# Expert lookups by token halves on two TensorE column groups, with the gelu and coefficient steps on ScalarE

## The chip, the core and the metric

One core of a Trainium2 chip runs the whole program. The time is the device time of one execution in microseconds (us). All arithmetic is 32-bit floating point.

## What is computed

Two layers of a backbone over three tiles of 128 tokens: one prompt tile (t = 0) and two sample tiles (t = 1, 2). Each layer is a modulated norm, one input projection (1024 to 2560 columns), two kinds of attention (6 + 6 heads) and a short convolution, an output projection, and then the PEER expert retrieval, which the change is about:

```python
q = (xc @ wq).reshape(P_CHUNK, P_HEADS, 2, P_HALF)
sc = jnp.einsum('thcd,hcnd->thcn', q, sub_keys)
s1, i1 = lax.top_k(sc[:, :, 0], P_TOPK)
s2, i2 = lax.top_k(sc[:, :, 1], P_TOPK)
...
top_s, pos = lax.top_k(cand, P_TOPK)
eidx = jnp.take_along_axis(cand_idx, pos, axis=-1)
gate = jax.nn.softmax(top_s, axis=-1)
u = jnp.take(u_tab, eidx, axis=0)
act = jax.nn.gelu(jnp.einsum('thkd,td->thk', u, xc))
vv = jnp.take(v_tab, eidx, axis=0)
return jnp.einsum('thk,thkd->td', gate * act, vv)
```

Every token of a tile looks up 8 heads x 16 experts; each expert is a row u and a row v of 1024 numbers, stored side by side (8 KB). The two layers make 2 x 3 x 128 = 768 steps of 128 rows each, called picks below (`PICKS`).

## The kernel before

Each engine runs one program written out by hand, with semaphores between them. A loop over the 768 picks is the backbone of all of them. Pick n is one expert of one head for the 128 tokens of a tile, one token a partition.

- GpSimd issues one indirect DMA a pick (L656) into `ring`, nine slots (`SLOTS`) of 128 rows of 8 KB. A slot is free for pick n when TensorE has used pick n - 9 (`v_used`).
- VectorE (`dot`, L1406) multiplies the u half with the normed tokens `h2` and sums along the row. For sample tiles the tokens are held in the PSUM tile `ps_tr` (`hold_rows`, L1090). For every two picks (`GROUP`) `polynomial` computes a + 0.044715 a^3 (L1413, L1414) and the product of dot and gate (L1418), ScalarE takes the tanh (L1077), VectorE makes the coefficient (`coefficients`, L1425).
- ScalarE turns each coefficient column into a diagonal matrix of 128 x 128 (`diagonals`, L1084), six buffers (`DIAGS`).
- TensorE multiplies the diagonal with the v half of the slot, twice 512 columns, and sums all 128 picks of a tile in `ps_acc` (`add_rows`, L904). The pair before the current one is added, behind the current pick's dense step. A 32-bit matmul call is two instructions in the trace.
- After 128 picks ScalarE copies the sum (L1094), TensorE broadcasts a modulation row into `ps_acc` (L679) and VectorE adds the result to `x` (`feed`, L1432).
- The search for the experts of a head (`route`, L1355 to L1384, VectorE) runs two heads ahead, spread over 8 picks.

The dense work of the next tiles runs beside the picks: `sides()` gives for each dense stage a range of picks, and `Beside.item(i)` advances each engine's program of that stage by what is due by its weights. The prompt and sample tiles of layer 0 fill picks 0 to 103, 128 to 167 (query projection); layer 1's prompt tile picks 168 to 351; its sample tiles 388 to 487 and 512 to 551. The other picks have nothing beside them. While layer 1's prompt tile is processed, `ps_tr` is taken by the held rows, and it makes do with single buffers in the other PSUM tiles (`tight`).

The modulation (`modulate`, L698) already uses column groups: four products of 32 output rows each, at `tile_position=(0, 32 * j)`.

## Time and profile before

| what | us |
|---|---|
| median of three runs (2680.59 to 2694.96) | 2682.74 |
| the profiled execution | 2686.64 |
| its span | 2684.8 |
| TensorE busy | 2230.6 (83%) |
| VectorE busy | 1793.1 (67%) |
| ScalarE busy | 600.2 (22%) |
| GpSimd busy | 789.9 (29%) |
| moved by DMA | 963.28 MB, mean 359 GB/s |

The span reaches from the first to the last instruction. Busy time of an engine is the time in which at least one of its instructions ran; TensorE overlaps its own instructions, so that single durations add up to more. The granted clock is the share of TensorE's full 2.4 GHz; its other level is 1.2 GHz.

### The profile page before, as it was taken

What the parts mean: (1) busy time and instruction counts of PE and PEld (TensorE: products, weight loads), DVE (VectorE), ACT (ScalarE), POOL (GpSimd) and SP (SyncE); (2) the same over time, 40 slices, a digit from 0 to 9 for tenths busy, and PEclk for the clock granted to TensorE, in tenths of its full rate; (3) what the DMA queues carried; (4) which work ended last, traced back from release to release, by engine and by line L of the source; (5) the groups of instructions that cost most, each with busy time, mean ns of one, the idle gap of its engine ahead of it and who ended that gap; (6) DMA issues with size and microseconds to landing.
All of it is one profiled execution on the core that took longest, in us unless ns stands there. A gap on an engine that the chain in (4) does not pass through costs nothing.

```text
span 2684.8 us, 23465 instructions
## 1 busy us (share of the span) xinstructions
PE 2230.6 (83%) x6452; PEld 1073.4 (40%) x6452; DVE 1793.1 (67%) x5249; ACT 600.2 (22%) x1836; POOL 789.9 (29%) x773
## 2 busy tenths in 40 slices
PE   6777988897899788778887799888889977777776
PEld 2245434444456333333443244444536533232232
DVE  1334467765676677776666757786677777787775
ACT  1222113322122122222211211332212221121111
POOL 0002222222433233322333322222243333333332
PEclk9978998898999998889999999999999999999999
DMA  9948899777999999979999978776899999999997
GB/s 361 387 183 341 308 343 359 263 257 261 389 408 400 394 413 417 395 288 350 416 416 418 417 276 329 265 272 248 323 418 411 404 421 422 421 407 421 416 415 298
DMA packets 188435, 963.28 MB, mean 359 GB/s; under 512 B 15992, under 2 KB 18424, under 8 KB 89232
## 3 DMA queue, kind: packets, MB, share of 16 engines
q0 software_dynamic: 110592, 805.36, 74.7%
q1 hardware_dynamic: 77712, 156.44, 15.9%
q8 instruction: 51, 0.84, 0.1%
q14 instruction: 80, 0.66, 0.1%
HBM read 959.12 MB, written 2.62 MB: 358 GB/s over the span
## 4 chain that ended last, share of the span: by engine, by line
PE 47%; DMA 22%; DVE 21%; issue 5%; ACT 3%; POOL 1%; SPq 0%; DVEq 0%; POOLq 0%; ACTq 0%
PE ps_acc L904 24%; DMA ring<-peer_uv,rows 17%; DVE ring L1406 8%; PE ps_mm L739 7%; PE ps_mm L886 5%; PE ps_mm L858 3%; DMA ring<-ada_w 2%; PE ps_mm L796 2%; POOL ring L656 1%; DMA weights<-w_in 1%; DMA weights<-peer_wq 1%; DMA weights<-ada_w 1%; PE ps_mb L679 1%; DVE poly L1413 1%; ACT poly L1077 1%
## 5 line engine op out<-in xcount | busy, mean ns | idle before, releaser
L904 PE MATMUL ps_acc<-ring,diags 128*128 128x512 f32 x3072 | 1456.2, 624 | 218.2 <-ACT diags L1084 215.2
L656 POOL DMA_INDIRECT ring<-peer_uv,rows x768 | 787.9, 1026 | 1864.6 <-PE ps_acc L904 1515.5
L904 PEld LDWEIGHTS ps_acc<-ring,diags 128*128 128x128 f32 x3072 | 591.5, 199 | 997.7 <-issue 645.9
L1406 DVE CUSTOM_DVE_ANT_0 ring<-ring,ps_tr 128x1024 f32<-128x1024 f32 x512 | 620.7, 1220 | 193.8 <-DMA ring<-peer_uv,rows 162.9
L1406 DVE CUSTOM_DVE_ANT_0 ring<-ring,h 128x1024 f32<-128x1024 f32 x256 | 310.8, 1223 | 44.9 <-DMA ring<-peer_uv,rows 27.2
L1077 ACT ACTIVATE poly<-poly 128x2 f32<-128x2 f32 x384 | 77.6, 202 | 1163.3 <-DVE poly L1414 1163.1
L1084 ACT ACTIVATE diags<-consts,coef 128x128 f32<-128x128 f32 x768 | 265.5, 393 | 115.9 <-DVE coef L1425 113.7
L1425 DVE SCALAR_TENSOR_TENSOR coef<-poly,gated 128x2 f32<-128x2 f32 x384 | 61.9, 161 | 221.5 <-ACT poly L1077 220.0
L886 PE MATMUL ps_mm<-hT,weights 128*128 128x128 f32 (+1 forms) x1024 | 188.4, 341 | 17.6 <-DMA weights<-peer_wq 9.3
L739 PE MATMUL ps_mm<-weights,hT 128*128 128x512 f32 x432 | 191.7, 597 | 12.3 <-DMA weights<-w_in 11.2
L886 PEld LDWEIGHTS ps_mm<-hT,weights 128*128 128x128 f32 x1024 | 167.9, 203 | 54.6 <-issue 32.9
L739 PEld LDWEIGHTS ps_mm<-weights,hT 128*128 128x128 f32 x432 | 82.7, 192 | 116.9 <-issue 115.2
L1418 DVE SCALAR_TENSOR_TENSOR gated<-dots,gate_inv,pair_top 128x2 f32<-128x2 f32 x384 | 83.0, 216 | 1.7
L1255 DVE TENSOR_REDUCE negmax<-ps_mm 128x1 f32<-128x384 f32 (+1 forms) x108 | 47.5, 464 | 39.6 <-PE ps_mm L796 38.7
L1414 DVE SCALAR_TENSOR_TENSOR poly<-poly,dots 128x2 f32<-128x2 f32 x384 | 62.2, 162 | 13.4
L1413 DVE SCALAR_TENSOR_TENSOR poly<-dots 128x2 f32<-128x2 f32 x384 | 61.7, 161 | 13.3
L858 PE MATMUL ps_mm<-weights,hT 128*128 128x512 f32 x160 | 70.3, 592 | 0.0
L1009 ACT ACTIVATE scores<-ps_mm,negmax 128x384 f32<-128x384 f32 (+1 forms) x108 | 54.4, 508 | 49.6 <-DVE negmax L1255 48.2
L1406 DVE DVE_READ_ACCUMULATOR2_ANT dots<- 128x1 f32 x768 | 63.3, 82 | 0.0
L1333 DVE TENSOR_TENSOR merged<-merged,ps_mb 128x512 f32<-128x512 f32 x12 | 8.2, 687 | 79.2 <-ACT merged L1039 79.2
L796 PE MATMUL ps_mm<-h,scores 32*128 32x384 f32 (+1 forms) x144 | 49.3, 543 | 11.1 <-ACT scores L1009 7.5
L1062 ACT ACTIVATE proj<-ps_mm 128x128 f32<-128x128 f32 (+1 forms) x64 | 20.8, 325 | 167.4 <-PE ps_mm L886 167.2
(201 smaller groups left out, 1498.4 us busy)
## 6 DMA issues: line engine op xcount, KB each, us to landing
weights<-w_in SPq DMA_DIRECT2D x17, 2048.0 KB, 15.8
weights<-peer_wq SPq DMA_DIRECT2D x16, 2048.0 KB, 18.7
weights<-ada_w SPq DMA_DIRECT2D x14, 2048.0 KB, 13.1
ring<-ada_w SPq DMA_DIRECT2D x10, 2048.0 KB, 16.6
ring<-peer_uv,rows POOLq DMA_INDIRECT x768, 12.0
weights<-w_out SPq DMA_DIRECT2D x6, 2048.0 KB, 21.6
ring<-w_in SPq DMA_DIRECT2D x3, 2048.0 KB, 20.0
ring<-w_out SPq DMA_DIRECT2D x2, 2048.0 KB, 16.2
```

Of the source, the lines that this page charges most:

```text
L656: pool.indirect_dma_start(ring[:, n % SLOTS, :], None, peer_uv1 if n >= PICKS // 2 else peer_uv0, bass.IndirectOffsetOnAxis(ap=picks, axis ...
L739: last = pe.matmul(mm(i), hT[:, k, j * P:(j + 1) * P], w[:, k, :], start=(k == 0), stop=(k == KC - 1))
L796: pe.matmul(scores_at(l, tiles, g, nk * P), q, k, start=True, stop=True, tile_position=(lo, 0)).then_inc(score_mm, 1)
L858: pe.matmul(mm(i), hT[:, k, j * P:(j + 1) * P], w[:, k, :], start=(k == 0), stop=(k == KC - 1))
L886: last = pe.matmul(mm(i, nt * P), w[:, k, (i % 4) * P:(i % 4 + 1) * P], hT[:, k, 0:nt * P], start=(k == 0), stop=(k == KC - 1))
L904: last = pe.matmul(ps_acc[:, b * NB:(b + 1) * NB], diags[:, n % DIAGS, :], ring[:, n % SLOTS, DM + b * NB:DM + (b + 1) * NB], start=(i == ...
L1077: act.activation(some, some, ACT.Tanh, scale=GELU_B).then_inc(tanh_ready, 1)
L1084: act.activation(diags[:, n % DIAGS, :], ident, ACT.Copy, scale=of_head(coef, n)).then_inc(diag_ready, 1)
L1406: dve.tensor_tensor_reduce(row, row, h, 1.0, 0.0, ALU.mult, ALU.add, of_head(dots, n)).then_inc(u_used, 1)
L1413: step.after(dve.scalar_tensor_tensor(out=some, in0=a, scalar=GELU_A, in1=a, op0=ALU.mult, op1=ALU.mult))
L1414: dve.scalar_tensor_tensor(out=some, in0=some, scalar=1.0, in1=a, op0=ALU.add, op1=ALU.mult).then_inc(poly_ready, 1)
L1418: step.after(dve.scalar_tensor_tensor(out=of_head(gated, n, GROUP), in0=a, scalar=gate_inv[:, head % 2:head % 2 + 1], in1=gates_of(head)[: ...
```

## The change

A pick now covers 64 tokens (half n % 2 of the tile) with two experts each: partition p and partition 64 + p belong to the same token. `h_twice` holds both halves of the tokens twice, one below the other, in SBUF. Expert numbers and gates are brought into that order by small copies on ScalarE (`spread`), 64 partitions x 8 columns each. The diagonal becomes a 128 x 64 matrix, two unit matrices on top of each other times the coefficient column, so that the product also adds the two experts of a token. Picks 2g and 2g + 1 go to columns 0 to 63 and 64 to 127 of the array, and so to the two halves of `ps_acc`.

The gelu is computed on ScalarE: VectorE's dot carries the factor sqrt(2/pi), Square gives the polynomial's second power, Tanh takes the dot as scale and as bias, one operation a pick, and Identity the gated dot as scale and bias. VectorE multiplies dot and gate (`gate_products`) and scales the gates once a head. `SLOTS` goes from 9 to 8, and the single-buffer cases of layer 1's prompt tile go. On ScalarE the whole chain stands ahead of the dense step of its pick.

```diff
-SLOTS = 9
+SLOTS = 8
...
-        diags = sb("diags", [P, DIAGS, P])
+        diags = sb("diags", [P, DIAGS, HALF])
...
+        h_twice = sb("h_twice", [P, 2, DM])
...
-        def scores_at(l, tiles, g, n):
-            return mm(0, n) if tight(l, tiles) else mm(g, n)
+        def scores_at(g, n):
+            return mm(g, n)
...
-            def add_rows(n):
+            def add_pair(g):
+                n = g * GROUP
...
-                pe.wait_ge(diag_ready, n + 1)
+                pe.wait_ge(diag_ready, n + GROUP)
                 for b in range(2):
-                    last = pe.matmul(ps_acc[:, b * NB:(b + 1) * NB], diags[:, n % DIAGS, :],
-                                     ring[:, n % SLOTS, DM + b * NB:DM + (b + 1) * NB], start=(i == 0), stop=(i == TILE - 1))
-                last.then_inc(v_used, 1)
+                    for j in range(2):
+                        last = pe.matmul(ps_acc[HALF * j:HALF * (j + 1), b * NB:(b + 1) * NB], diags[:, (n + j) % DIAGS, :],
+                                         ring[:, (n + j) % SLOTS, DM + b * NB:DM + (b + 1) * NB],
+                                         start=(i == 0), stop=(i == TILE - GROUP), tile_position=(0, HALF * j))
+                        if b:
+                            last.then_inc(v_used, 1)
...
-            def gelu_tanh(g):
-                act.wait_ge(poly_ready, g + 1)
-                some = of_head(poly, g * GROUP, GROUP)
-                act.activation(some, some, ACT.Tanh, scale=GELU_B).then_inc(tanh_ready, 1)
-
             def diagonals(g):
-                act.wait_ge(coef_ready, g + 1)
-                for n in range(g * GROUP, (g + 1) * GROUP):
-                    if n >= DIAGS:
-                        act.wait_ge(v_used, n - DIAGS + 1)
-                    act.activation(diags[:, n % DIAGS, :], ident, ACT.Copy, scale=of_head(coef, n)).then_inc(diag_ready, 1)
+                n = g * GROUP
+                act.wait_ge(gated_ready, g + 1)
+                step.after(act.activation(of_head(poly, n, GROUP), of_head(dots, n, GROUP), ACT.Square, scale=GELU_A ** 0.5 / GELU_B))
+                for k in range(n, n + GROUP):
+                    a, t = of_head(dots, k), of_head(poly, k)
+                    last = act.activation(t, t, ACT.Tanh, scale=a, bias=a)
+                step.after(last)
+                for k in range(n, n + GROUP):
+                    gate = of_head(gated, k)
+                    last = act.activation(of_head(coef, k), of_head(poly, k), ACT.Identity, scale=gate, bias=gate)
+                step.after(last)
+                for k in range(n, n + GROUP):
+                    if k >= DIAGS:
+                        act.wait_ge(v_used, k - DIAGS + 1)
+                    act.activation(diags[:, k % DIAGS, :], pair_ident, ACT.Copy, scale=of_head(coef, k)).then_inc(diag_ready, 1)
...
             def hold_rows(tau):
-                act.wait_ge(u_used, (tau if tau - 1 in SAMPLES else 0) * TILE)
-                act.wait_ge(h_ready, nth(tau // T, S_TILES, 2, 2 * len(S_TILES) - 1))
-                act.activation(ps_tr[:], h2[:, tau % T, :], ACT.Copy).then_inc(h_held, 1)
+                tiles = S_TILES if tau % T else P_TILES
+                act.wait_ge(u_used, tau * TILE)
+                act.wait_ge(h_ready, nth(tau // T, tiles, 2, 2 * len(tiles) - 1))
+                for half in range(2):
+                    for q in range(2):
+                        act.activation(h_twice[HALF * q:HALF * (q + 1), half, :], h2[HALF * half:HALF * (half + 1), tau % T, :],
+                                       ACT.Copy).then_inc(h_held, 1)
...
+            def spread(to, tokens, ready):
+                for half in range(2):
+                    for q in range(2):
+                        act.activation(to[HALF * q:HALF * (q + 1), half:TOPK:2],
+                                       tokens[HALF * half:HALF * (half + 1), q * PER_HALF:(q + 1) * PER_HALF],
+                                       ACT.Copy).then_inc(ready, 1)
...
-                dve.tensor_tensor_reduce(row, row, h, 1.0, 0.0, ALU.mult, ALU.add, of_head(dots, n)).then_inc(u_used, 1)
+                dve.tensor_tensor_reduce(row, row, h_twice[:, half, :], GELU_B, 0.0, ALU.mult, ALU.add, of_head(dots, n)).then_inc(u_used, 1)
-
-            def polynomial(g):
+            def gate_products(g):
                 n = g * GROUP
...
-                step.after(dve.scalar_tensor_tensor(out=some, in0=a, scalar=GELU_A, in1=a, op0=ALU.mult, op1=ALU.mult))
-                dve.scalar_tensor_tensor(out=some, in0=some, scalar=1.0, in1=a, op0=ALU.add, op1=ALU.mult).then_inc(poly_ready, 1)
...
+                dve.tensor_tensor(of_head(gated, n, GROUP), of_head(dots, n, GROUP), of_head(gates, n, GROUP),
+                                  ALU.mult).then_inc(gated_ready, 1)
```

How the order moves is seen at three places. ScalarE, among the attention heads of a sample tile in layer 1 (`L1009` and, in the changed kernel, `L1005` are the exponentials of a head, `L1017` and `L1013` the copies of its transposed weights), before:

```order
L1009 ACTIVATE scores,rowsum<-ps_mm,negmax 128x384
L1077 ACTIVATE poly<-poly 128x2
L1017 ACTIVATE scores<-ps_tr 128x384
L1009 ACTIVATE scores,rowsum<-ps_mm,negmax 128x384
L1084 ACTIVATE diags<-consts,coef 128x128 x2
L1017 ACTIVATE scores<-ps_tr 128x384
```

and now:

```order
L1005 ACTIVATE scores,rowsum<-ps_mm,negmax 128x384
L1074 ACTIVATE poly<-dots 128x2
L1077 ACTIVATE poly<-poly,dots 128x1 x2
L1081 ACTIVATE coef<-poly,gated 128x1 x2
L1086 ACTIVATE diags<-consts,coef 128x64 x2
L1013 ACTIVATE scores<-ps_tr 128x384
L1005 ACTIVATE scores,rowsum<-ps_mm,negmax 128x384
```

The copy and the exponentials of a head stood between tanh and diagonals; they now stand behind the whole chain of seven operations.

TensorE at the same heads (`L796`, then `L794`, are the scores, `L904`, then `L902`, the lookups), before:

```order
L796 MATMUL ps_mm<-h,scores 128x384 x2
L807 MATMUL ps_tr<-consts,scores 128x128 x3
L822 MATMUL ps_mb<-proj,scores 128x64 x2
L822 MATMUL ps_mb<-scores 128x64
L904 MATMUL ps_acc<-ring,diags 128x512 x4
```

and now:

```order
L794 MATMUL ps_mm<-h,scores 128x384 x2
L805 MATMUL ps_tr<-consts,scores 128x128 x3
L820 MATMUL ps_mb<-proj,scores 128x64 x2
L820 MATMUL ps_mb<-scores 128x64
L902 MATMUL ps_acc<-ring,diags 64x512 x4
```

The order and the number of calls stay; the four calls of a pair write 64 partitions each.

VectorE in a stretch of lookups alone, before:

```order
L1406 ISA ring,dots<-ring,ps_tr 128x1024
L1406 ISA dots 128x1
L1413 SCALAR_TENSOR_TENSOR poly<-dots 128x2
L1414 SCALAR_TENSOR_TENSOR poly<-poly,dots 128x2
L1418 SCALAR_TENSOR_TENSOR gated<-dots,gate_inv,pair_top 128x2
L1425 SCALAR_TENSOR_TENSOR coef<-poly,gated 128x2
L1406 ISA ring,dots<-ring,ps_tr 128x1024
```

and now:

```order
L1429 ISA ring,dots<-ring,h_twice 128x1024
L1429 ISA dots 128x1
L1437 TENSOR_TENSOR gated<-dots,gates 128x2
L1429 ISA ring,dots<-ring,h_twice 128x1024
L1429 ISA dots 128x1
```

Of four small operations behind each second dot one is left, and VectorE no longer waits for ScalarE between two pairs.

## Rows read from the trace of the kernel before

**Rows 1.** The page's first part: busy time of each engine

```profile
PE 2230.6 (83%) x6452; PEld 1073.4 (40%) x6452; DVE 1793.1 (67%) x5249; ACT 600.2 (22%) x1836; POOL 789.9 (29%) x773
```

**Rows 2.** Windows: us, busy us (x instructions) of each engine, PEclk, DMA share, GB/s

```profile
100.00:200.00 100.00, 68.98 (x348) 37.91 (x349) 31.26 (x99) 19.50 (x58) 0.29 (x1) 0.81 0.69 255
...
208.00:694.00 486.00, 421.62 (x1372) 214.23 (x1373) 293.75 (x813) 123.00 (x345) 120.08 (x101) 0.92 0.82 305
...
868.00:1439.00 571.00, 467.75 (x1276) 222.16 (x1274) 402.17 (x1222) 126.05 (x411) 177.66 (x187) 0.93 0.96 388
...
1538.00:1953.00 415.00, 374.08 (x1122) 189.73 (x1121) 280.75 (x784) 116.33 (x321) 113.04 (x98) 0.95 0.77 289
...
2016.00:2127.00 111.00, 109.86 (x374) 67.02 (x373) 78.26 (x233) 28.10 (x93) 35.44 (x39) 1.00 1.01 409
2127.00:2668.00 541.00, 416.56 (x870) 166.11 (x869) 417.71 (x1255) 101.47 (x348) 202.98 (x212) 0.96 1.00 413
```

**Rows 3.** Waits from 1538 to 1953 us: engine, line, releaser: us, times, longest

```profile
POOL ring L656 <- PE ps_acc L904: 276.1, 59, 13.1
```

**Rows 4.** The chain that ended last, one pair of lookups: start us, us, what

```profile
1556.92 3.44 PE ps_acc L904 x8
```

**Rows 5.** L698 from 29.5 to 33.5 us: timeline, then duration ns min/median/max

```profile
29.59 3.38 PE L698 MATMUL ps_acc<-ring,condT 128*32 128x512 f32 x16 [3.47 <-DMA ring<-ada_w]
L698 PE MATMUL ps_acc<-ring,condT x16: 794/1058/1063, 29.6 to 32.2; 128*32 128x512 f32 x16
```

**Rows 6.** Windows of L904 alone: us, TensorE busy, weight loads busy

```profile
208.00:694.00 486.00, 189.75 (x398) 77.75 (x399) 0.92 0.82 305
...
868.00:1439.00 571.00, 357.28 (x742) 145.46 (x740) 0.93 0.96 388
...
1538.00:1953.00 415.00, 180.63 (x390) 74.75 (x390) 0.95 0.77 289
```

**Rows 7.** The page's groups, VectorE: line, op, out<-in xcount | busy us, mean ns

```profile
L1406 DVE CUSTOM_DVE_ANT_0 ring<-ring,ps_tr 128x1024 f32<-128x1024 f32 x512 | 620.7, 1220 | 193.8 <-DMA ring<-peer_uv,rows 162.9
L1406 DVE CUSTOM_DVE_ANT_0 ring<-ring,h 128x1024 f32<-128x1024 f32 x256 | 310.8, 1223 | 44.9 <-DMA ring<-peer_uv,rows 27.2
...
L1418 DVE SCALAR_TENSOR_TENSOR gated<-dots,gate_inv,pair_top 128x2 f32<-128x2 f32 x384 | 83.0, 216 | 1.7
...
L1414 DVE SCALAR_TENSOR_TENSOR poly<-poly,dots 128x2 f32<-128x2 f32 x384 | 62.2, 162 | 13.4
```

**Rows 8.** Groups of ScalarE by form

```profile
L1084 ACT ACTIVATE diags<-consts,coef 128x128 f32<-128x128 f32 x768 | 265.5, 393 | 115.9 <-DVE coef L1425 113.7 <-PE ps_acc L904 2.1
L1077 ACT ACTIVATE poly<-poly 128x2 f32<-128x2 f32 x384 | 77.6, 202 | 1163.3 <-DVE poly L1414 1163.1
...
L1090 ACT ACTIVATE ps_tr<-h 128x1024 f32<-128x1024 f32 x4 | 4.0, 1006 | 0.0
...
L945 ACT ACTIVATE rstd<-sumsq,consts 128x2 f32<-128x2 f32 x4 | 1.2, 296 | 0.0
```

**Rows 9.** The chain that ended last, from a dot to its matmuls

```profile
2313.71 1.22 DVE ring L1406
...
2316.32 2.00 PE ps_acc L904 x4
```

**Rows 10.** The page's DMA issues: engine, op, xcount, us to landing

```profile
ring<-peer_uv,rows POOLq DMA_INDIRECT x768, 12.0
```

**Rows 11.** A tile's end: timeline of GpSimd, then windows

```profile
2361.30 0.94 POOL L656 DMA_INDIRECT ring<-peer_uv,rows  x1 [6.36 <-PE ps_acc L904]
...
2350.00:2360.00 10.00, 6.08 (x15) 2.30 (x14) 7.11 (x15) 1.87 (x5) 1.87 (x2) 1.00 1.01 419
2360.00:2370.00 10.00, 9.99 (x24) 4.17 (x23) 8.98 (x28) 2.98 (x11) 4.68 (x5) 1.00 0.88 323
```

**Rows 12.** Timeline of TensorE, lookups and then scores on 64 rows

```profile
519.13 3.17 PE L904 MATMUL ps_acc<-ring,diags 128*128 128x512 f32 x7
522.23 0.91 PE L796 MATMUL ps_mm<-h,scores 64*128 64x384 f32 x2
```

More of the change, by code:

```diff
@@ L54 @@
 QROWS = P // QUADS
+HALF = P // 2
+PER_HALF = TOPK // 2
 GROUP = 2
@@ L521, in group_nth, with held @@
             return (l * 2 + (tiles == S_TILES)) * per + i + 1
-        def held(tau):
-            return tau // T * len(S_TILES) + tau % T
+        def held(tau, half):
+            return tau * 4 + half * 2 + 2
         def slot_nth(l, tiles, i):
@@ L772, in dense_stages @@
                         pe.matmul(ps_mb[:, 0:CW], shift(1 - P), w_.conv_u[:, 0, :], start=False, stop=True)
-                    last = pe.matmul(conv_up(l, tiles), up, w_.conv_u[:, j, :], start=True, stop=(t != 1))
+                    last = pe.matmul(conv_up, up, w_.conv_u[:, j, :], start=True, stop=(t != 1))
                     if t == 1:
-                        last = pe.matmul(conv_up(l, tiles), shift(P - 1), w_.conv_u[:, 1, :],
+                        last = pe.matmul(conv_up, shift(P - 1), w_.conv_u[:, 1, :],
                                          start=False, stop=True)
@@ L795, in scores @@
                             k = w_.kT[lo:lo + n, c, :, :].rearrange("p j n -> p (j n)")
-                            pe.matmul(scores_at(l, tiles, g, nk * P), q, k, start=True, stop=True, tile_position=(lo, 0)).then_inc(score_mm, 1)
+                            pe.matmul(scores_at(g, nk * P), q, k, start=True, stop=True, tile_position=(lo, 0)).then_inc(score_mm, 1)
                     def transpose_probs(head):
@@ L828, in dense_stages @@
                     for head in range(HEADS):
-                        if head + 1 < HEADS and not tight(l, tiles):
+                        if head + 1 < HEADS:
                             scores(head + 1)
@@ L832, in dense_stages @@
                             transpose_probs(head - 1)
-                        if head + 1 < HEADS and tight(l, tiles):
-                            scores(head + 1)
                         if head >= 2:
@@ L910, in gate_sum_rows @@
                 broadcast(ps_acc[:], tau // T, tau % T, GATE2).then_inc(gate2_bc, 1)
-            def add_group(g):
-                for k in range(GROUP):
-                    add_rows(g * GROUP + k)
             for which in FIRST:
@@ L1008, in exps @@
                                 act.wait_ge(mix_ready, nth(l, tiles, B_HEADS, j * B_HEADS + head - 2 - A_HEADS))
-                            act.activation(w_.probs[:, probs_slot(head, second), 0:nk * P], scores_at(l, tiles, g, nk * P), ACT.Exp, bias=negmax[:, u:u + 1],
+                            act.activation(w_.probs[:, probs_slot(head, second), 0:nk * P], scores_at(g, nk * P), ACT.Exp, bias=negmax[:, u:u + 1],
                                            accum_out=rowsum[:, u:u + 1]).then_inc(exp_ready, 1)
@@ L1092, in copy_sum, with spread_gates @@
+            def spread_gates(n):
+                act.wait_ge(gate_scaled, n + 1)
+                spread(gates[:, n % 2, :], gates_of(n), gates_ready)
             def copy_sum(tau):
@@ L1100, in _ @@
             side = Beside(programs)
+            for n in range(AHEAD):
+                spread_rows(n)
             gate_exps(0)
+            spread_gates(0)
             for i in range(PICKS):
                 tau, j = i // TILE, i % TILE
[L1104 removed]
+                if j == 0:
                     hold_rows(tau)
                 if i % GROUP == GROUP - 1:
[L1107 removed]
+                    diagonals(i // GROUP)
                 side.item(i)
+                if i % TOPK == 1 and AHEAD <= i // TOPK + 1 < ALL_HEADS:
+                    spread_rows(i // TOPK + 1)
                 if i % TOPK == 4 and i // TOPK + 1 < ALL_HEADS:
                     gate_exps(i // TOPK + 1)
[L1111 to L1112 removed]
+                if i % TOPK == 9 and i // TOPK + 1 < ALL_HEADS:
+                    spread_gates(i // TOPK + 1)
                 if tau and j == FEED_AT - 1:
                     copy_sum(tau - 1)
[L1115 to L1116 removed]
             copy_sum(DEPTH * T - 1)
@@ L1456, in _ @@
                     gate_top(head + 1)
+                if k == 7 and head + 1 < ALL_HEADS:
+                    gate_scale(head + 1)
                 dot(i)
                 if i % GROUP == GROUP - 1:
-                    polynomial(i // GROUP)
+                    gate_products(i // GROUP)
                 side.item(i)
-                if i % GROUP == GROUP - 1:
-                    coefficients(i // GROUP)
                 if i >= TILE and i % TILE == FEED_AT:
```

109 lines of the change are left out of this document (48 added, 61 removed).

## Prediction

> **What bounds the kernel now.** I read the profile's totals first, then the table of stages, then the waits inside single stages, then rows of single operations. The totals [rows 1] give TensorE 2230.6 us of 2684.8 (83%), VectorE 67%, ScalarE 22%; an average says nothing of what ends last in a stage, so the stage table decides [rows 2]. Its stretches follow the lookups ("picks") that VectorE's products had reached. Three kinds of stage come out.
>
> - Lookups alone (2127 to 2668 us, picks 552 to 767, and short stretches like it): 413 GB/s, DMA share 1.00, 541 / 215 = 2.52 us a pick. The gathers move without a pause: this is DMA's own pace, and TensorE, 77% busy, is not the limit.
> - Lookups beside little dense work (868 to 1439, 2016 to 2127 and its twin in layer 0, 758 to 868): 388 and 409 GB/s, close to that pace.
> - Lookups beside a layer's two sample tiles (208 to 694, call it A, 104 picks; 1538 to 1953, call it D, 100 picks): only 305 and 289 GB/s, with TensorE busy 421.6 of 486 us and 374.1 of 415. The gathers wait for slots that TensorE frees, 276.1 us in D alone [rows 3]. These are TensorE's stages.
>
> So 901 us are TensorE's, the rest is the memory's or the start's (208 us before the first product, which the change hardly touches).
>
> **The change, part by part.**
>
> *TensorE.* Before, a pair of picks is four calls of 512 columns, eight instructions, 3.44 us at the full clock, one after another [rows 4]. The change keeps four calls and eight instructions, but sends pick n to columns 0 to 63 of the array and pick n+1 to columns 64 to 127. Whether two groups run together is shown by the modulation, the one step of before with column groups: 16 instructions of 512 columns on four groups took 3.38 us at the 1.2 GHz level, while one lasted 1.058 us by the median [rows 5]. One after another, at the 2 x 0.43 us that 512 columns take at that level (twice the 3.44 / 8 of the full clock), they would take 13.8 us. Four groups truly run as four. Two groups should give 1.72 us a pair. The lookups' TensorE time [rows 6] halves: in A from 189.8 to 94.9 us, in D from 180.6 to 90.3, in 868 to 1439 (call it C) from 357.3 to 178.6. The busy sums become 421.6 - 94.9 = 327 in A, 374.1 - 90.3 = 284 in D, 467.8 - 178.6 = 289 in C.
>
> *VectorE.* Each pair loses two polynomial steps and the coefficient step, 162 ns each (the row of one, the others alike) [rows 7], and the three-operand gate becomes a plain product: I take 161 for 216. That is 0.54 us a pair: 28 us in A, leaving 266; 27 in D, leaving 254. Scaled gates add 48 small steps, some 8 us in all. The dot itself reads the held rows from SBUF where it read PSUM for four of six tiles; it cost 1220 and 1223 ns by either way, so nothing.
>
> *ScalarE.* A pair costs 0.20 (tanh) + 0.69 (two diagonals) = 0.89 us now. Afterwards: one Square (0.20), two Tanh and two Identity that take both scale and bias from a column, two diagonals of half the width. No row has both operands as columns. Lower bound: 0.20 each. Upper: an operation with one such operand took 296 against tanh's 202 without [rows 8], so 0.09 each, two make 0.39; I take that, overlapped as the diagonals are, 0.70 for two. Half a diagonal: 393 less 64 of its 128 columns, about 0.34, two make 0.60. Sum 0.20 + 0.70 + 0.70 + 0.60 = 2.2 us, and about 0.25 for three hand-overs by semaphore on its own results. It is 1.3 us busy more a pair (bounds 0.5 and 1.5), 500 us in all. Spreads of rows and gates: eight copies a head of 8 columns at 0.20, 1.6 x 48 = 77 us. Holding the rows: four copies of 1.006 us at each of six tile starts, for one at four. ScalarE ends near 600 + 500 + 77 + 20 = 1200 us, 45 to 48%, in D at 116 + 65 + 10 = 191 of 415. It is not the bound by its sum. But it now does its whole chain of 2.4 us before the dense step of the same pick, where before the dense step lay between tanh and diagonals; queued behind it are the exponentials of the attention heads, for which TensorE waits.
>
> *The hand-over of a pair.* Without dense work the chain went from a dot's end at 2314.93 to the first matmul at 2316.32, 1.4 us [rows 9]. Now it holds one product (0.2), Square, two Tanh, two Identity, both diagonals (TensorE waits for the pair) and their hops: about 2.7, 1.3 longer. TensorE then frees both slots after 1.7 us, where it took 1.7 and 3.4: the second slot comes 0.4 sooner, the first 1.3 later, which at 2.52 us a pick is a fifth of a slot on average.
>
> *Eight slots for nine.* A gather takes 12.0 us from issue to landing [rows 10] and one is issued each 2.52 us, so 4.8 of the nine are under way. One fewer, and that fifth, leave near 3.6. That the engines can go on with less is shown at the end of a tile: no gather was issued in the 6.36 us ahead of 2361.30, some two and a half picks' time, and they still moved 419 GB/s to 2360; only the next 10 us show a dip to 323 [rows 11]. I take nothing for steady lookups; the bounds are a gain or loss of 1%, 6 us a way.
>
> *The tile ends.* That dip cost (419 - 323) / 419 x 10 = 2.3 us. After the change ScalarE makes two copies (2.0 us) before the first dot of a tile and four (4.0) before its first chain, which pushes the copy of the sum, the broadcast and the feed back by 3 us, with 2.5 us less in slots. I take 3 us more at each of five ends, 15 (bounds 0 and 5.5 each, 28).
>
> *PSUM.* The held rows leave ps_tr, so layer 1's prompt tile (in C) gets its double buffers back. C moves 388 GB/s x 571 = 222 MB, which at 420 is 528 us: at most 43 us to win.
>
> **The sum.** At 420 GB/s, A's 305 x 486 = 148 MB need 353 us and D's 289 x 415 = 120 MB need 286. In both TensorE (327, 284) and VectorE (266, 254) now stand close below. Three engines that near each other, coupled in order, don't reach the floor. Before, the top engine ran at 421.6 / 486 = 0.87 and 0.90; in C DMA ran at 528 / 571 = 0.92. I take 0.85 in A and 0.83 in D, where ScalarE's chain is queued among the heads: 415 and 345, gains of 71 and 70. C at 0.96 is 550, gain 21. The two short stages are at 409 of 420 GB/s or little below: 5 together. Less 15 for the tile ends: 71 + 70 + 21 + 5 - 15 = 152. The profiled execution took 2686.6 us (span 2684.8), so 2535; the median of the runs is 4 us below it. **I predict 2530 us.** With every stage at the floor and no loss it is 2687 - 133 - 129 - 43 - 9 = 2373, the least the traffic allows.
>
> **The rule on drains.** Rows first: the attention's scores already run on a part of the array's rows, and the first of them, on 64, started at 522.23, before the last of the seven lookup matmuls on all rows had ended at 522.30 [rows 12]. Nothing was drained there, and the sum has no term for it. The mechanism that would change it: each pair switches the array to half columns and back, and each switch waits for what is under way. A matmul lasts 592 ns by the rows and the next starts after 430, so a switch would cost 0.16, two a pair 0.32: 17 us in A, 16 in D, covered elsewhere, and 2563 in all. The Trainium skill, "TensorEngine Tiling (Array Packing)", section Key Properties, says that changing the tiling mode drains the engine, and by it the time would be 2563; those rows, of row groups, do not agree, and no row shows column groups beside full ones closely.
>
> **Rivals.**
> 1. *Nearer the floor.* If TensorE's slack lets the others run on, A and D reach 0.95 of the DMA pace (372, 301), C 0.98 (539), tile ends 10: 114 + 114 + 32 + 5 - 10 = 255, so 2428. For it: C reached 0.92 while single-buffered. Against: VectorE at 266 of 372. Chance 0.15.
> 2. *Drains at each switch*, as above: 2563, chance 0.12.
> 3. *ScalarE bounds the attention.* 24 heads fall in some 30 picks of A and of D; each takes 0.58 to 1.2 of exponential, 0.2 of accumulator reading and 0.48 of copy, 40 us together, and 15 chains of 2.45 add 37, in a part that at DMA's pace would last 80. With semaphore hops that leaves no room: half of A's and D's gain goes, 80 + 70 less: 2600 to 2620. Chance 0.18.
> 4. *The clock falls: slower.* The low level is granted after idle stretches: 100 to 200 us, with TensorE 69% busy, got 0.81 of full speed, the lookups alone at 77% got 0.96 [rows 2]. With half the lookup work gone, TensorE idles more. Its 327 us in A grow by the share s of time at 1.2 GHz; at s = 0.49 they fill the 486 us, in D at 0.46. Beyond that it is slower: at s = 0.6, 523 and 454, 76 us lost, 21 won in C, 15 at the ends: near 2755. Against: a TensorE that becomes the bound is busy, and then gets the full clock. Chance 0.04. The Trainium skill, "TensorE: Matmul & The Clock Gate", section on HAM oscillation, tells of the fallback by idle gaps; the trace agrees that the level falls after them.
> 5. *The two groups don't overlap.* Then TensorE's sums stay, ScalarE's chain and the tile ends are added: 2686 + 15 + 15 = 2715. The modulation speaks against it [rows 5]. Chance 0.03.
>
> **How the numbers follow.** Forecast 0.48, rivals 0.15, 0.12, 0.18, 0.04, 0.03. The range runs from just below rival 1 to just above rival 3: 2420 to 2640. A measurement of this kernel tells 0.5%, 13 us, from no change. Faster by more: all cases but 4 and 5 and a little of 3, 0.90; within 0.5%: 0.04; slower 0.06.
>
> **What would show it.** Right: eight lookup matmuls in about 1.72 us; TensorE near 1500 us busy (more at the low level), VectorE near 1610, ScalarE near 1200; D and A at 340 to 360 GB/s; lookups alone still at 2.5 us a pick, with a somewhat lower granted clock that costs nothing. Wrong: a gather stage below 410 GB/s (the slots), TensorE waiting for exponentials in the heads (rival 3), a clock under 0.7 in A or D (rival 4), eight matmuls in 3.4 us at the full clock (rival 5).

## The result, and the profile after

The changed kernel takes 2648.2 us (median of 4 runs, 2643.4 to 2650.0) against 2682.7 of the kernel before in the same session: a ratio of 0.986, 95% interval 0.983 to 0.989. It is faster, by 34 us where 152 were forecast, and the time lies 8 us above the range. The first lines of its page:

```profile
span 2645.3 us, 23982 instructions
...
PE 1826.4 (69%) x6452; PEld 728.3 (28%) x6452; DVE 1636.9 (62%) x4145; ACT 1161.7 (44%) x3776; POOL 899.1 (34%) x773
```

TensorE gave up 404 us of busy time [rows 1], VectorE 156, ScalarE took on 562. The same stages as in [rows 2], by windows of the changed kernel (us, busy us of each engine, clock, DMA share, GB/s):

```profile
213.00:662.00 449.00, 370.00 (x1418) 173.11 (x1418) 272.28 (x662) 198.73 (x607) 115.89 (x101) 0.87 0.85 323
...
845.00:1410.00 565.00, 360.65 (x1262) 135.32 (x1262) 364.60 (x957) 255.82 (x871) 213.21 (x184) 0.79 0.97 392
...
1514.00:1896.00 382.00, 317.43 (x1118) 145.95 (x1115) 261.65 (x643) 186.75 (x566) 109.30 (x98) 0.89 0.82 314
...
1967.00:2079.00 112.00, 85.65 (x364) 48.72 (x360) 69.79 (x175) 55.43 (x189) 42.52 (x39) 0.94 0.93 381
2079.00:2628.00 549.00, 308.84 (x866) 68.47 (x868) 373.57 (x946) 254.67 (x882) 258.34 (x211) 0.76 0.99 410
```

Since all kernels here keep the order of picks, their times can be laid side by side: us between the starts of VectorE's products of the named picks, in the profiled executions. The last two columns are runs told of below: e10 makes the lookups light on every engine, e11 is the fastest version.

| picks | before | changed | e10 | e11 |
|---|---|---|---|---|
| 0 to 104 (A) | 485.6 | 448.8 | 411.0 | 437.7 |
| 104 to 128 | 63.8 | 68.7 | 65.1 | 64.0 |
| 128 to 168 | 110.8 | 114.2 | 111.0 | 114.1 |
| 168 to 352 (C) | 570.8 | 565.1 | 541.1 | 554.0 |
| 352 to 388 | 98.3 | 104.2 | 97.3 | 101.3 |
| 388 to 488 (D) | 415.8 | 382.1 | 351.4 | 378.9 |
| 488 to 512 | 63.0 | 70.5 | 64.9 | 63.6 |
| 512 to 552 | 110.8 | 112.6 | 110.4 | 113.1 |
| 552 to 767 | 541.4 | 548.9 | 542.0 | 543.5 |

A and D gave 36.8 + 33.7 = 70.5 us, half of the 141 forecast. C gave 6 of 21. And the six other stretches lost 31 us together where 10 were forecast (a gain of 5, a loss of 15), most of it in those that hold a tile's end.

The costliest groups (line, engine, out<-in xcount | busy us, mean ns | idle before, releaser):

```profile
L654 POOL DMA_INDIRECT ring<-peer_uv,rows x768 | 897.1, 1168 | 1717.9 <-PE ps_acc L902 1295.5
L902 PE MATMUL ps_acc<-ring,diags 128*64 128x512 f32 x3072 | 974.8, 770 | 520.9 <-ACT diags L1086 517.2
...
L1077 ACT ACTIVATE poly<-poly,dots 128x1 f32<-128x1 f32 x768 | 255.3, 379 | 12.7
L1081 ACT ACTIVATE coef<-poly,gated 128x1 f32<-128x1 f32 x768 | 255.2, 379 | 12.7
L1086 ACT ACTIVATE diags<-consts,coef 128x64 f32<-128x64 f32 x768 | 225.3, 340 | 12.4
```

The lookups' matmuls went from 1456.2 us busy to 974.8, not to half; a Tanh or an Identity with two column operands takes 379 ns (0.39 was taken), half a diagonal 340 (0.34).

What a pair costs among dense work is in the timeline of TensorE in D (start, us, what):

```profile
1599.61 1.46 PE L902 MATMUL ps_acc<-ring,diags 128*64 128x512 f32 x6
...
1601.00 7.13 PE L737 MATMUL ps_mm<-weights,hT 128*128 128x512 f32 x16
...
1608.06 1.94 PE L902 MATMUL ps_acc<-ring,diags 128*64 128x512 f32 x8
...
1609.93 6.28 PE L737 MATMUL ps_mm<-weights,hT 128*128 128x512 f32 x14
```

From 1608.06 to 1609.93 eight matmuls took 1.87 us, where 1.72 was forecast: the two groups run together. But 0.15 is over, and the sixteen dense ones before them took 7.06 where the same step took 6.87 before. It is no accident of this place: of those that the trace has whole and at the full clock, all 15 pairs ahead of such a dense step took 1.87, and all 19 dense steps ahead of a pair 7.06. The chain that ended last has the dense step in both kernels, first before (a projection step), then changed:

```profile
1570.65 6.87 PE ps_mm L739 x16
```

```profile
1535.11 7.06 PE ps_mm L737 x16
```

So going to half columns and back costs 0.15 + 0.19 = 0.34 us a pair, close to the 0.32 at which rival 2 priced the drain. The rule in the Trainium skill, "TensorEngine Tiling (Array Packing)", section Key Properties, that a change of the tiling mode drains the engine, agrees with it.

The rows of before had shown it too, and the prediction misread them. In [rows 12] it compared the start of the scores with the end of the last lookup, but ends of matmuls are modelled. By the starts, the seven lookups took 522.23 - 519.13 = 3.10 us up to the scores on 64 rows, and seven steps of 0.43 are 3.01: the change to row groups cost 0.09 us. A change to or from half columns makes the same step 0.09 longer; the rest of the 0.34 lies in the first steps behind each change.

### The profile page after: what moved, and what is told of

It reads as the page before. It is cut to its first block, busy times and chain, and to the rows that moved or that the text cites. A ratio compares the mean times of both kernels' runs of the same rounds, so it can differ in the third digit from the quotient of the medians.

```text
span 2645.3 us, 23982 instructions
## 1 busy us (share of the span) xinstructions
PE 1826.4 (69%) x6452; PEld 728.3 (28%) x6452; DVE 1636.9 (62%) x4145; ACT 1161.7 (44%) x3776; POOL 899.1 (34%) x773
## 4 chain that ended last, share of the span: by engine, by line
PE 32%; DMA 31%; DVE 16%; ACT 10%; issue 7%; POOL 3%; SPq 0%; DVEq 0%; POOLq 0%; ACTq 0%
DMA ring<-peer_uv,rows 25%; PE ps_acc L902 13%; DVE ring L1429 7%; PE ps_mm L737 6%; POOL ring L654 3%; PE ps_mm L882 3%; PE ps_mm L854 3%; ACT poly L1077 2%; DMA ring<-ada_w 2%; ACT diags L1086 2%; ACT coef L1081 1%; DMA weights<-w_in 1%; DMA weights<-ada_w 1%; DMA weights<-peer_wq 1%; PE ps_mm L794 1%
## 5 line engine op out<-in xcount | busy, mean ns | idle before, releaser
L654 POOL DMA_INDIRECT ring<-peer_uv,rows x768 | 897.1, 1168 | 1717.9 <-PE ps_acc L902 1295.5
L902 PE MATMUL ps_acc<-ring,diags 128*64 128x512 f32 x3072 | 974.8, 770 | 520.9 <-ACT diags L1086 517.2
L1429 DVE CUSTOM_DVE_ANT_0 ring<-ring,h_twice 128x1024 f32<-128x1024 f32 x768 | 939.1, 1225 | 570.0 <-DMA ring<-peer_uv,rows 517.3
L902 PEld LDWEIGHTS ps_acc<-ring,diags 128*64 128x64 f32 x3072 | 226.2, 163 | 1153.4 <-ACT diags L1086 783.4
L1074 ACT ACTIVATE poly<-dots 128x2 f32<-128x2 f32 x384 | 77.8, 203 | 901.4 <-DVE gated L1437 900.4
L1077 ACT ACTIVATE poly<-poly,dots 128x1 f32<-128x1 f32 x768 | 255.3, 379 | 12.7
L1081 ACT ACTIVATE coef<-poly,gated 128x1 f32<-128x1 f32 x768 | 255.2, 379 | 12.7
L1086 ACT ACTIVATE diags<-consts,coef 128x64 f32<-128x64 f32 x768 | 225.3, 340 | 12.4
L1437 DVE TENSOR_TENSOR gated<-dots,gates 128x2 f32<-128x2 f32 x384 | 61.9, 161 | 13.3
L794 PE MATMUL ps_mm<-h,scores 32*128 32x384 f32 (+1 forms) x144 | 56.0, 588 | 18.0 <-ACT scores L1005 14.0
L1429 DVE DVE_READ_ACCUMULATOR2_ANT dots<- 128x1 f32 x768 | 63.6, 83 | 0.0
L1005 ACT ACTIVATE scores<-ps_mm,negmax 128x384 f32<-128x384 f32 (+1 forms) x108 | 54.0, 504 | 20.1 <-DVE negmax L1280 19.6
L1013 ACT ACTIVATE scores<-ps_tr 128x384 f32<-128x384 f32 (+1 forms) x72 | 29.3, 408 | 65.0 <-PE ps_tr L805 64.9
L820 PE MATMUL ps_mb<-proj,scores 128*128 128x64 f32 x240 | 41.7, 295 | 17.1 <-ACT scores L1013 17.0
```

The lines of the kernel that those rows point to most:

```text
L654: pool.indirect_dma_start(ring[:, n % SLOTS, :], None, peer_uv1 if n >= PICKS // 2 else peer_uv0, bass.IndirectOffsetOnAxis(ap=picks, axis ...
L794: pe.matmul(scores_at(g, nk * P), q, k, start=True, stop=True, tile_position=(lo, 0)).then_inc(score_mm, 1)
L902: last = pe.matmul(ps_acc[HALF * j:HALF * (j + 1), b * NB:(b + 1) * NB], diags[:, (n + j) % DIAGS, :], ring[:, (n + j) % SLOTS, DM + b * N ...
L1074: step.after(act.activation(of_head(poly, n, GROUP), of_head(dots, n, GROUP), ACT.Square, scale=GELU_A ** 0.5 / GELU_B))
L1077: last = act.activation(t, t, ACT.Tanh, scale=a, bias=a)
L1081: last = act.activation(of_head(coef, k), of_head(poly, k), ACT.Identity, scale=gate, bias=gate)
```

## The experiments

Four theories of the missing gain: the ninth slot; ScalarE's chain ahead of the dense step; TensorE still the limit, at a lower clock; the dense stages' own chain of hand-overs, which no relief of the lookups shortens. The tile ends are a fifth matter. Ratios are to the kernel before, run on the same chip, with 95% intervals. The changed kernel, at 0.986 (0.983 to 0.989), was measured beside the kernel before only, so a difference between it and a run below carries some 10 us of uncertainty.

**e1_before_8slots.** The kernel before, with one slot less.

```diff
-SLOTS = 9
+SLOTS = 8
```

> The kernel before with eight slots in place of nine, nothing else. Theory 'slots' (the ninth slot was what the dense stages lived on, and its loss takes the missing gain of 70 us in the two sample stages): in a sample stage a slot's round of 37.8 us over 9 gives 4.2 us a pick, over 8 it would give 4.7, so the whole would be 60 to 100 us slower, near 2760. Theory 'TensorE still bounds' (its work per pick sets the pace, the slots only wait longer for it): under 15 us slower, the rest of it at the five tile ends.

2702.4 us, ratio 1.005 (1.004 to 1.007): 15 us slower. In its profiled execution, at 2709.6 us, A took 10.9 of the difference, C 7.2 and D 1.9. The slot was worth half a per cent in the old kernel. It did not carry D; "slots" falls as the main cause. In the changed kernel the slot was not tried alone.

**e2_old_gelu.** Halves and column groups, with the gelu and its order as before.

```diff
-                step.after(act.activation(of_head(poly, n, GROUP), of_head(dots, n, GROUP), ACT.Square, scale=GELU_A ** 0.5 / GELU_B))
...
+                act.activation(some, some, ACT.Tanh, scale=GELU_B).then_inc(tanh_ready, 1)
...
+                step.after(dve.scalar_tensor_tensor(out=some, in0=a, scalar=GELU_A, in1=a, op0=ALU.mult, op1=ALU.mult))
+                dve.scalar_tensor_tensor(out=some, in0=some, scalar=1.0, in1=a, op0=ALU.add, op1=ALU.mult).then_inc(poly_ready, 1)
...
+                dve.scalar_tensor_tensor(out=of_head(coef, n, GROUP), in0=of_head(poly, n, GROUP), scalar=1.0,
+                                         in1=of_head(gated, n, GROUP), op0=ALU.add, op1=ALU.mult).then_inc(coef_ready, 1)
```

> The changed kernel with the gelu as before: polynomial and coefficient on VectorE, one tanh a pair on ScalarE, diagonals behind the dense step; halves, column groups, eight slots and held rows stay. Theory 'ScalarE chain' (seven operations ahead of the dense step hold up the heads and the tile ends): 2570 to 2600, A and D each 20 to 35 us shorter. Rival 'TensorE and its clock bound A and D': within 10 us of the changed kernel's 2648 or slower, since VectorE takes back 0.5 us a pair, about 200 us of work.

2649.4 us, ratio 0.986 (0.984 to 0.989), A 452.5, D 385.8, where the theory of ScalarE's chain wanted 2570 to 2600. The gelu on ScalarE, in the place where the change has it, is worth nothing; what VectorE gains, the longer chain most likely takes, as the next run suggests. The halves with their column groups give the same time without it.

**e3_chain_split.** Only the place of the chain's second half on ScalarE.

```diff
+                    tanhs(i // GROUP)
+                side.item(i)
+                if i % GROUP == GROUP - 1:
                     diagonals(i // GROUP)
-                side.item(i)
```

> The changed kernel, only that on ScalarE Square and Tanh stand ahead of the dense step of their pick and Identity and the diagonals behind it, as tanh and diagonals stood before. Theory 'ScalarE chain': some half of what the old gelu gives back, 10 to 30 us faster than 2648. Rival: no difference, or slower by up to 15 us, as the diagonals come later and TensorE holds the slots longer.

2631.8 us, ratio 0.979 (0.976 to 0.982), 16 us under the changed kernel: A 438.0 for 448.8, D 379.9 for 382.1. Rival 3 is true in kind, and small. With its chain in this place the gelu on ScalarE is worth some 16 us.

**e4_half_columns.** Half the lookups' matmuls, save for the first and last pair of each tile: the sums of the second 512 columns are left out.

```diff
-                for b in range(2):
+                both = i == 0 or i == TILE - GROUP
+                for b in range(2 if both else 1):
```

> The changed kernel with the lookups' second 512 columns left out, save for the first and last pair of each tile: half the lookups' TensorE work is not done, everything else is. If TensorE's time bounds A and D (its busy share is 82 and 83% there at clocks of 0.87 and 0.89), both get 30 to 50 us shorter, and the whole is near 2570, or less is won if the clock falls with it. If the chains on ScalarE and VectorE or the ring bound them, under 15 us in all.

2641.0 us, ratio 0.983 (0.980 to 0.986), within the noise of the changed kernel. A 448.8 and D 380.9, as there. The window of D in e4, all instructions, then D of the changed kernel with L902 alone, then e4's lookups alone:

```profile
1506.00:1887.00 381.00, 301.35 (x936) 146.40 (x932) 262.02 (x645) 188.88 (x574) 112.60 (x102) 0.80 0.82 315
```

```profile
1514.00:1896.00 382.00, 104.96 (x388) 26.27 (x384) 0.89 0.82 314
```

```profile
1508.00:1889.00 381.00, 67.12 (x204) 12.01 (x204) 0.80 0.82 317
```

The lookups were busy 38 us less, the rest of TensorE 301 - 67 = 234 where it was 317 - 105 = 212: 22 more for the same dense work, as the granted clock went from 0.89 to 0.80. More than half of the lookup work taken off TensorE is given back in slower dense matmuls, so this run relieved TensorE by 16 us in D and not by 38. It can't tell whether TensorE has stopped to count there, or whether dense matmuls that take longer stand in the way of the gain.

**e5_no_hold.** The rows of a tile copied once only.

```diff
-                if j == 0:
+                if i == 0:
                     hold_rows(tau)
...
-                if n % TILE < 2:
+                if n < 2:
                     dve.wait_ge(h_held, held(n // TILE, half))
```

> The changed kernel with the four copies of a tile's rows made only for the first tile; the five later sets of copies and the waits for them are left out, so the later products use the first tile's rows. Theory 'tile ends' (the copies and what queues behind them cost some 6 us at each of five ends): 20 to 30 us faster than 2648. Rival 'the ends are long by the sum's copy, the broadcast and the feed alone': under 8 us.

The later products use the first tile's rows. 2621.8 us, ratio 0.975 (0.972 to 0.979): 26 us, as the theory of the tile ends said. At the end at pick 640 the changed kernel shows, by GpSimd's timeline and the windows:

```profile
2322.35 1.48 POOL L654 DMA_INDIRECT ring<-peer_uv,rows  x1 [12.79 <-PE ps_acc L902]
```

```profile
2310.00:2320.00 10.00, 5.54 (x9) 1.79 (x11) 3.20 (x5) 2.92 (x9) 0.00 (x0) 0.50 0.59 245
2320.00:2330.00 10.00, 7.08 (x30) 1.69 (x26) 7.76 (x21) 6.62 (x23) 5.80 (x6) 0.95 0.54 188
```

No gather for 12.8 us, where it was 6.4, and DMA down for 20: (420 - 245) / 42 + (420 - 188) / 42 = 9.7 us lost, where [rows 11] gave 2.3.

**e7_dot_quarter.** VectorE's products over 256 of 1024 columns, three quarters left out.

```diff
-                dve.tensor_tensor_reduce(row, row, h_twice[:, half, :], GELU_B, 0.0, ALU.mult, ALU.add, of_head(dots, n)).then_inc(u_used, 1)
+                row = row[:, 0:DM // 4]
+                dve.tensor_tensor_reduce(row, row, h_twice[:, half, 0:DM // 4], GELU_B, 0.0, ALU.mult, ALU.add, of_head(dots, n)).then_inc(u_used, 1)
```

> The changed kernel with each of VectorE's products over the first 256 of 1024 columns; three quarters of the product are left out. It takes some 0.8 us a pick, 80 us in A and in D, off VectorE. If VectorE's share in front of the dense steps holds A and D, each gets 30 to 60 us shorter and the whole is near 2570. If the dense stage's own chain through TensorE, ScalarE and back holds them, under 10 us each.

2581.5 us, ratio 0.962 (0.959 to 0.966). 80 us less for VectorE in each gives 24 in A (425.2) and 19 in D (362.8), between the two expectations: the stages shrink by a quarter to a third of what VectorE's products shrink.

**e8_zero_columns.** Four more calls a pair with weights of zero, which makes TensorE about as long at a pair as before.

```diff
+                if 0 < i < TILE - GROUP:
+                    for b in range(2):
+                        for j in range(2):
+                            pe.matmul(ps_acc[HALF * j:HALF * (j + 1), b * NB:(b + 1) * NB], zeros[:, 0:HALF],
+                                      mods[:, 0, 0:NB], start=False, stop=False, tile_position=(0, HALF * j))
```

> The changed kernel with four more calls a pair on the same two column groups, with a stationary of zeros, so the sums are unchanged: TensorE is as long at a pair as in the kernel before. If TensorE's free time is what A and D gained, they go back to near 480 and 415 us, the whole to near 2710. If the clock takes with one hand what the free time gives (full-clock share up to 0.95 again, dense matmuls shorter), A and D grow by under 25 us each, the whole is 2660 to 2690. Lookups alone stay at 2.5 us a pick by either.

2741.5 us, ratio 1.021 (1.017 to 1.024). A 496.6, D 429.3. Its windows of D and of the lookups alone:

```profile
1563.00:1992.00 429.00, 391.91 (x1522) 168.45 (x1522) 261.77 (x642) 190.18 (x575) 111.18 (x100) 0.94 0.75 282
2174.00:2723.00 549.00, 404.58 (x1722) 118.87 (x1720) 373.22 (x945) 254.61 (x882) 266.23 (x213) 0.97 0.99 410
```

Some 75 us more of TensorE in D cost 47 there. That is more than either expectation had ("near 2710" for the whole), and the kernel is slower than the one before: TensorE is busy 392 us in D, and was 374. So the column groups are what pays: 93 us of the kernel's time against this version. The rest of the change (eight slots, chain, ends, the drains) costs some 55, since 2741 stands against 2686. In the lookups alone the extra work costs nothing, and the clock is 0.97 instead of 0.76. In D it is 0.94 instead of 0.89, and by the trace the dense work on TensorE takes 201 us instead of 212.

**e9_lookups_first.** The split chain, and on TensorE the pair ahead of the dense step.

```diff
-                side.item(i)
                 if i % GROUP == GROUP - 1 and i // GROUP >= LATE_GROUPS:
                     add_pair(i // GROUP - LATE_GROUPS)
+                side.item(i)
```

> The split chain on ScalarE (2631.8), and on TensorE the pair of lookups ahead of the dense step in place of behind it. Slots come free one dense step sooner, each dense step starts up to 1.7 us later. If the ring (slots held while a dense step of 7 us runs) holds A and D: 10 to 30 us faster than 2632. If the dense chain holds them: the same or up to 15 us slower.

2734.2 us, ratio 1.016 (1.011 to 1.022): 102 us slower than e3, with A at 492.4 and D at 423.3.

```profile
1564.00:1987.00 423.00, 329.95 (x1106) 142.79 (x1105) 261.63 (x644) 183.66 (x562) 108.92 (x98) 0.87 0.75 282
```

TensorE is busy 330 of 423 us, not full, and yet D is 43 us longer, with hardly more work. The waits of TensorE in D say why; first e9, then the same row of e3:

```profile
PE ps_acc L902 <- ACT diags L1090: 60.7, 29, 6.4
```

```profile
PE ps_acc L902 <- ACT diags L1090: 4.1, 4, 2.2
```

Where the pair stands ahead of the dense step, TensorE stops at the pair's diagonals, and the dense step stops with it. The expectation's "up to 15 us" had left this wait out. So the run shows that D is held by when its dense steps start, not by TensorE's work alone. It doesn't show how long the dense chain is by itself, since it put a wait of 61 us into it.

**e10_light_lookups.** e4 and e7 together, and on ScalarE the diagonals alone.

```diff
-                step.after(act.activation(of_head(poly, n, GROUP), of_head(dots, n, GROUP), ACT.Square, scale=GELU_A ** 0.5 / GELU_B))
...
-                    act.activation(diags[:, k % DIAGS, :], pair_ident, ACT.Copy, scale=of_head(coef, k)).then_inc(diag_ready, 1)
+                    act.activation(diags[:, k % DIAGS, :], pair_ident, ACT.Copy, scale=of_head(gated, k)).then_inc(diag_ready, 1)
```

> The changed kernel with the lookups light on every engine: a quarter of each product's columns on VectorE, half the columns on TensorE, and Square, Tanh and Identity left out on ScalarE (the gated dot is the coefficient). Gathers and dense work stay. What A and D still take is close to the dense stages' own chain. If that chain holds them (its steps wait for each other whatever the lookups do), they stay above 400 and 340 us, far over the 353 and 286 of the traffic. If the lookups' load, spread over three engines, holds them, they fall near 370 and 310.

2526.5 us, ratio 0.940 (0.939 to 0.942), A 411.0 and D 351.4.

```profile
1439.00:1790.00 351.00, 296.15 (x928) 145.16 (x928) 182.88 (x643) 111.05 (x318) 95.25 (x98) 0.82 0.87 341
```

VectorE is 52% and ScalarE 32% busy, and D still takes 351 us, 65 over what its traffic needs and longer than the 345 that I forecast for the full work. So the traffic alone is not the floor here. But the run doesn't leave the dense chain alone, for two reasons. First, TensorE is as busy as in the changed kernel, 296 of 351 us, or 0.84 of D for 0.83. The lookups alone are 63 of it:

```profile
1439.00:1790.00 351.00, 63.41 (x196) 11.63 (x196) 0.82 0.87 341
```

The dense work takes the other 233 us. It took 212 in the changed kernel and 193 in the kernel before, at granted clocks of 0.82, 0.89 and 0.95. Second, memory stands in D's chain. The wait of VectorE for gathers in D, which was 3.8 us before, and the longest pieces of the chain that ended last:

```profile
DVE ring L1422 <- DMA ring<-peer_uv,rows: 78.4, 39, 7.6
```

```profile
1489.50 22.24 DMA weights<-w_in
...
1563.87 13.45 DMA ring<-peer_uv,rows
...
1777.69 16.02 DMA ring<-peer_uv,rows
```

Transfers make up a fifth of D's chain here and none of it in the kernel before. The changed kernel has one of 30 us, a block of weights for the query projection; TensorE itself stood idle for only the last 4.9 us of it:

```profile
1860.21 30.05 DMA weights<-peer_wq
```

So 411 and 351 us are what A and D take with light lookups, at a lower clock and with the gathers still there. No run shows what they would take at the old clock, or with the weights fetched earlier.

**e11_early_hold.** The split chain of e3, and the copies of the next tile's rows ahead of the last pair's chain.

```diff
-                act.wait_ge(u_used, tau * TILE)
...
                 for half in range(2):
+                    if tau:
+                        act.wait_ge(u_used, tau * TILE - 1 + half)
...
-                if j == 0:
-                    hold_rows(tau)
+                if i == 0:
+                    hold_rows(0)
+                if j == TILE - 1 and tau + 1 < DEPTH * T:
+                    hold_rows(tau + 1)
```

> The split chain (2631.8), with a tile's rows copied ahead of the chain of the last pair before it, the first half as soon as the last but one product is done. Each tile end should lose 2 to 4 us of its 6: 8 to 18 us faster than 2632, so 2614 to 2624. If the ends are held by the sum's way through ScalarE, TensorE and VectorE: 0 to 5 us.

2601.4 us (2598.7 to 2609.3), ratio 0.969 (0.967 to 0.971): 30 us under e3 by the times and 26 by the ratios, about what the copies cost in e5, and the fastest full version: 1.8% under the changed kernel and 3.1% under the one before. At its tile end, the same two views:

```profile
2270.07 0.94 POOL L654 DMA_INDIRECT ring<-peer_uv,rows  x1 [5.88 <-PE ps_acc L902]
```

```profile
2270.00:2280.00 10.00, 5.35 (x18) 1.78 (x20) 7.42 (x14) 3.91 (x14) 4.54 (x4) 0.95 0.82 294
2280.00:2290.00 10.00, 5.80 (x22) 1.36 (x18) 7.08 (x22) 5.04 (x18) 5.65 (x6) 0.84 1.00 388
```

The longest pause is 5.9 us for 12.8, and (420 - 294) / 42 + (420 - 388) / 42 = 3.8 us are lost for 9.7. VectorE had waited 30.6 us for the copies in the changed kernel, in 12 waits, and waits 4.2 in two here. By the profiled executions the gain over e3 lies in the five stretches that hold a tile's end, 29 us together.

**e12_weights.** e11 with other weights of the sample stages.

```diff
-WEIGHTS = {False: dict(norm=9, proj=8, late_proj=4, qk=2.5, keys_t=1.5, tile=6, head=4.2, last=2, out=10, pq=7),
+WEIGHTS = {False: dict(norm=15, proj=7, late_proj=4, qk=2.5, keys_t=1.5, tile=8, head=4.2, last=4, out=8, pq=6),
```

> The one with the early copies, and the sample stages' weights moved: more picks beside norms, merges and tiles (15, 8, 4 for 9, 6, 2), fewer beside projections, output and queries (7, 8, 6 for 8, 10, 7). If the dense chain has slack for a pick where it waits and none where TensorE is full, A and D get 5 to 15 us shorter each. If its own length is all that counts, no difference to the one with the early copies.

2611.5 us, ratio 0.972 (0.970 to 0.974), A 439.0, D 379.6: no gain, rather a loss of some 8 us, which A and D don't show. Picks moved from one dense step to another leave these stages as long as they were, as the expectation's "no difference" had it for them.

**e13_group_after_group.** The two loops of a pair swapped.

```diff
-                for b in range(2):
-                    for j in range(2):
+                for j in range(2):
+                    for b in range(2):
```

> The changed kernel with the two loops of a pair swapped: both calls of the first column group, then both of the second. If the groups run together only where neighbouring calls differ in group, a pair takes 3.0 to 3.4 us for 1.7 and A and D go back towards 480 and 415 (whole near 2700). If each group takes its own next call, the pair stays near 1.7 to 2.2 us and the whole within 10 us of 2648.

2646.8 us, ratio 0.985 (0.983 to 0.987), A 450.2, D 383.4: no difference. A pair and a dense step in D:

```profile
1534.49 1.94 PE L902 MATMUL ps_acc<-ring,diags 128*64 128x512 f32 x8
1536.37 7.13 PE L737 MATMUL ps_mm<-weights,hT 128*128 128x512 f32 x16
```

The eight took 1.88 us, though all calls of the second group stand behind all of the first. They run beside them and don't wait their turn.

## Why the prediction was wrong

The direction was right, the size was not: 34 us for 152. By its steps:

- *What bounds the kernel.* "These are TensorE's stages" was right as far as it went: e8 shows that TensorE's time counts (75 us more cost 47). The other way it buys little: e4 took 16 us net off TensorE in D, and D lost 1.
- *Two groups run as two.* Right, 1.87 us a pair for 3.44.
- *The step that failed*: "The busy sums become 421.6 - 94.9 = 327 in A, 374.1 - 90.3 = 284 in D", with the drains at nothing and the dense work as long as before. TensorE was busy 370 and 317 us. In D the lookups take 105 us, not 90, and the dense work 212, not 374 - 181 = 193. The drains, if every pair paid what the places above show, are 50 x 0.34 = 17 of the 33; the granted clock, 0.89 for 0.95, is most likely the rest, which no run shows by itself. The forecast had TensorE busy for 327 / 415 = 0.79 of A and 284 / 345 = 0.82 of D; the changed kernel has 0.82 and 0.83. At the forecast shares the measured busy times would make 470 and 386 us, against 449 and 382 measured. By this estimate the term is large enough for the whole miss in both stages.
- *The coupling.* With it fell "Three engines that near each other, coupled in order, don't reach the floor. ... I take 0.85 in A and 0.83 in D", measured against the traffic: it came to 353 / 449 = 0.79 and 286 / 382 = 0.75. Part of it is the order of hand-overs in the dense work: 16 us by ScalarE's place (e3), 102 by TensorE's (e9). With light lookups A and D still take 411 and 351 us (e10), where the forecast had 415 and 345 with all of the lookups. From 351 to 382 lie VectorE's products (19, e7), ScalarE's place (2, e3) and some 10 that no run tells apart. That hand-overs alone hold the 351 is not shown: TensorE is 84% busy there, at a clock of 0.82, and a fifth of the chain is transfers.
- *ScalarE.* Costs right: 1162 us busy for 1200, single operations within 3%. Rival 3 named a true mechanism and priced it at 70 to 80 us; it is 16 (e3), and most of that in A. That the gelu's move gains nothing (e2) the sum didn't see.
- *Eight slots.* Taken at nothing; e1 measures 15 us in the old kernel, mostly in A and C, which I had bounded for the steady lookups alone.
- *The tile ends.* Taken at 15, bounds 0 and 28; e5 measures 26 for the copies. The step "pushes the copy of the sum ... back by 3 us" left out that the copies themselves stood behind the last pair's chain of 2.4 us.
- *C.* 21 forecast, 6 measured; it has the tile end of pick 256 in it. e11, with cheaper ends, has 17.
- *Rivals.* Nearer the floor: no. Drains: real, at the forecast price a pair; "Nothing was drained there" was a misreading of [rows 12]. The clock: it fell as rival 4 said, to 0.82 over the whole span for 0.94, and most likely took part of the gain. No overlap: no.

The range's upper end was drawn from single rivals. Three of them came true at once, each in part. The drains (33 by the forecast's price) and ScalarE's place (16) don't reach the end of the range by themselves, and the clock's part is not measured. What stays open: how much of A and D the lower clock costs by itself, and how much the hand-overs and the transfers do. No run held the work and changed the clock alone.

## What to carry to other kernels

When an engine is 90% busy in a stage, ask what the stage would take without the part you remove: a run that leaves the whole side work light (e10) comes nearer to it than the traffic does. Then look whether the light run really freed the engine. Here TensorE's busy share stayed at 0.84, as the clock fell and the dense matmuls took longer. Dense hand-overs laid into a fixed range of background work also depend on the order on every engine's queue: moving one step cost 102 us (e9) or gave 16 (e3). And where a buffer must be refilled between two tiles, place the refill by the last reader of each half: that gave 26 to 30 us here, where the whole change had given 34.

## What the runs showed of the hardware

- Two column groups of 64 ran at once, eight matmuls in 1.87 us for 3.44, in either order of the calls (1.88 in e13). Going to half columns and back cost 0.15 + 0.19 us a pair, and a change from the full array to 64 rows 0.09 us (522.23 - 519.13 = 3.10 us for seven steps of 0.43).
- The granted clock fell with TensorE's own work. In the lookups alone it was 0.96 before, with TensorE busy 417 of 541 us; 0.76 in the changed kernel, busy 309 of 549; 0.97 in e8, busy 405 of 549; and 0.51 in e4, busy 217 of 548, which is nearly all of the stretch at the 1.2 GHz level:

```profile
2068.00:2616.00 548.00, 217.27 (x444) 33.74 (x444) 373.85 (x946) 254.49 (x882) 268.31 (x211) 0.51 0.99 409
```

- A copy on ScalarE of 64 partitions x 1024 into SBUF takes as long as one of 128 partitions into PSUM did before (1.05 and 1.01 us), so here splitting it by partitions doubled its cost:

```profile
L1095 ACT ACTIVATE h_twice<-h x24: 1039/1054/1057, 210.5 to 2306.3; 64x1024 f32<-64x1024 f32 x24
```
